# Every fourth value unit of the sparse attention moved from TensorE to VectorE

## The chip, the cores and the metric

The kernel runs on 1 core of one Trainium2 chip. The metric is the time of the whole kernel on the device in microseconds (us). Before the change it took 1844.66 us, the median of 3 runs (1839.91 to 1847.01). Engines are named as the profile names them: PE (TensorE, its weight loads PEld), DVE (VectorE), ACT (ScalarE), POOL (GpSimd), SP (SyncE).

## The reference, cut to what matters

One decoder layer is applied to 256 prompt tokens and to 32 sample tokens (8 requests of 4). Each sample token attends to 256 keys and values that an indexer picked out of a paged cache, with 8 heads of 128. The part that the change touches is the last line:

```python
def sparse_attend(q, k_sel, v_sel, idx, valid, q_pos, rel_bias):
    logits = jnp.einsum('bthd,btkhd->bthk', q, k_sel) * (HEAD_DIM ** -0.5)
    ...
    p = jax.nn.softmax(logits, axis=-1)
    out = jnp.einsum('bthk,btkhd->bthd', p, v_sel)
```

Around it stand the projections of the same layer: all 288 tokens times `w_in` (2048 to 11,264 columns here), the mixing products and the MLP.

## The kernel before, in words

**Units.** The 256 picked rows of a sample token are handled as 64 units (`UNITS`). A unit is one gather by POOL (`gather`, L1650) of 128 rows of 1024 floats, 512 KB: 32 tokens on groups of 4 partitions. The rows land in a ring of 5 buffers `kv` (`RK`); first come the 64 units of keys, which DVE multiplies and reduces to logits (`weigh`, L1387 and L1392), then, after the softmax, the 64 units of values. The new token's own values lie in `vnrep`, its keys in `knrep`.

**A value unit before.** DVE writes the unit's 128x8 probabilities `lg[:, v, :]`, spread over a 0/1 table of 32 tokens, into one of two buffers `sp` (`spread_unit`, L1449, 128x256). PE then multiplies, head by head, 8 times 128x32 by 128x128 (`unit_sum`, L758), and adds everything in bank 6 of PSUM. In the trace a unit's 8 products stand as 16 records.

**What PE does between units.** The value units are threaded through the projection by `w_in`. Its 44 pairs of weight tiles are called periods here: period p is `win_half(p, 0)` and `win_half(p, 1)`, 8 chunks c of 12 products each (L413 to L415, 128x288). The products are kept exact by splitting each weight into a high part VH, cast by ACT (`highs`, L875), and a low part VL, the difference, by POOL (L1636) or, in periods 30 to 37, at every odd chunk by DVE (`lows`, L1382). VH and VL are rings of 4 chunks, so the high part of chunk n waits until PE has used chunk n - 4, and the low part waits for the high one. The value units lie in periods 30 to 37, unit v = 8 (p - 30) + c behind chunk c. PE does them in pairs: behind every odd chunk `values_at` issues unit v - 1 and unit v. In periods 31 to 38 PE also does one head of the prompt's attention: `prompt_logits` at the start (L719, L720), `prompt_turn` for the head before after chunk 3 (L398), `prompt_out` after chunk 7 (L734, L735).

**What DVE does, in program order.** Its program is a loop over periods and chunks (from L1493). At every even c it issues two spreads, v and v + 1, each of which waits until PE has done with the buffer of two units before. Then comes the low part of chunk 8p + c + 3. Then, by period: 30 has the rest of the prompt's top-k (`prompt_top`, MAX8 and MATCH_REPLACE8, L1341 and L1342); 31 and 32 the short convolution (`conv_tile` at c = 2, 3, 6, 7, L1484 to L1488), and 32 ends with a product over 128x2304 (L1515), for which ACT waits; 31 to 37 have `prompt_row` at c = 1 (L1461 to L1468) and `prompt_scale` at c = 5 (L1474 to L1476).

**What POOL does.** For each unit, the low parts that are due, then the gather, which waits until the unit that held the buffer 5 units ago is done (`unit_summed`). SP loads the `w_in` tiles, 4 x 512 KB a period.

Of the kernel before, what the change touches and what calls it, by code (L numbers as in the profile page):

```python
# [5 lines left out]
ALU = mybir.AluOpType  # L6
# [60 lines left out]
NEWKEY = 35  # L67
ACT_UNITS = []


# [46 lines left out]
def build(nc, I, O):  # L117
    with ExitStack() as ctx:
# [142 lines left out]
        def const(name, rows=P):  # L261
# [14 lines left out]
            "win_evac chunk_used vl_pool vl_dve ptf_ready ptw_read newpos_read rbk_ready qn_turned qn_copied q_wide rows_ready oneb_ready oneb_turned oneb_copied "  # L276
            "bias_done bias_copied wh_piece up_ready prod_ready unit_added "
            "pscore_done pscore_relu pscore_acc kp_turned kp_copied sscore_done sscore_relu scomb_done scomb_added "
# [113 lines left out]
        def _(pe):  # L392
# [361 lines left out]

            def unit_sum(ring, rows, first=False):
                for h in range(H):
                    q, c = NS * (h % 4), h // 4 * HD
                    m = pe.matmul(PM[q:q + NS, 6, c:c + HD], sp[:, ring, h, :], rows[:, h * HD:h * HD + HD],  # L758
                                  start=(first and h < 4), stop=False, skip_group_check=True)
                m.then_inc(S["unit_summed"], 1)  # L760

            def v_unit(v):
                n = UNITS + v
                pe.wait_ge(S["sp_ready"], v + 2)
                pe.wait_ge(ks[n % RK], 16 * (n // RK + 1))
                unit_sum((1 + v) % 2, kv[:, n % RK, :])

            def values_at(p, half):
                def after(j):
                    v = UNIT * (p - VP) + 4 * half + j  # L770
                    if v == 0:
                        pe.wait_ge(S["sp_ready"], 1)
                        unit_sum(0, vnrep[:], True)
                    if j % 2 and v < UNITS:
                        v_unit(v - 1)
                        v_unit(v)
                return after

# [53 lines left out]
        def _(act):  # L832
# [271 lines left out]
            for p in range(VP, AP0 + H + 1):  # L1104
                h = p - AP0
                if p == VP + UNITS // UNIT:
                    highs(UNIT * p + 5)
                    act.wait_ge(S["unit_summed"], UNITS + 1)
                    copy(osb, bank(6, 0, 2 * P)).then_inc(S["o_copied"], 1)
# [78 lines left out]
        def _(dve):  # L1188
# [259 lines left out]
            def spread(ring, col):  # L1448
                dve.tensor_tensor(sp[:, ring], const("s32").unsqueeze(1).to_broadcast([P, H, NS]), col, ALU.mult).then_inc(S["sp_ready"], 1)  # L1449

            def spread_unit(v):

                if v:
                    dve.wait_ge(S["unit_summed"], v)
                spread((1 + v) % 2, lg[:, v, :].unsqueeze(2).to_broadcast([P, H, NS]))

# [36 lines left out]
            for p in range(VP, AP0 + H):  # L1493
                for c in range(UNIT):
                    v = UNIT * (p - VP) + c
                    if c % 2 == 0 and v < UNITS:
                        spread_unit(v)
                        spread_unit(v + 1)
                    lows(UNIT * p + c + 4)
                    if p == VP:  # L1500
                        if c < TOPP // 8 - 2:
# [119 lines left out]
        def _(pool):  # L1621
# [17 lines left out]
            def gather(n):  # L1639

                src, u = ("cache_k", n) if n < UNITS else ("cache_v", n - UNITS)
                if RK <= n < UNITS + RK:
                    k, added = n - RK, sum(m <= n - RK for m in ACT_UNITS)
                    if k in ACT_UNITS:
                        pool.wait_ge(S["unit_added"], added)
                    else:
                        pool.wait_ge(S["unit_read"], k + 1 - added + (k > NEWKEY))
                elif n >= UNITS + RK:
                    pool.wait_ge(S["unit_summed"], u - RK + 2)
                pool.indirect_dma_start(out=kv[:, n % RK, :], out_offset=None, in_=I[src],  # L1650
# [129 lines left out]
```

## Time and profile before

| | |
|---|---|
| time, median of 3 runs | 1844.66 us (1839.91 to 1847.01) |
| the profiled execution, its own time | 1839.17 us |
| its span, first to last instruction | 1837.4 us |
| PE busy in the span | 1777.5 us (97%) |
| DVE, ACT, POOL busy | 1035.2, 689.2, 589.1 us |
| mean granted TensorE clock | 0.987 |
| first and last value unit's products on PE | 551.2 and 702.0 us |

The value units of the cache take the stretch from 551 to 702 us. Busy PE is not PE at its peak: records of PE overlap, so the cost of a product is read from one start to the next. "idle before" names what the engine waited for. A busy share near 1 on a second engine in the same window says that this engine may be the one that sets the pace there.

### The profile page before, as it was taken

What the parts mean: (1) busy time and instruction counts of PE and PEld (TensorE: products, weight loads), DVE (VectorE), ACT (ScalarE), POOL (GpSimd) and SP (SyncE); (2) the same over time, 40 slices, a digit from 0 to 9 for tenths busy, and PEclk for the clock granted to TensorE, in tenths of its full rate; (3) what the DMA queues carried; (4) which work ended last, traced back from release to release, by engine and by line L of the source; (5) the groups of instructions that cost most, each with busy time, mean ns of one, the idle gap of its engine ahead of it and who ended that gap; (6) DMA issues with size and microseconds to landing.
All of it is one profiled execution on the core that took longest, in us unless ns stands there. A gap on an engine that the chain in (4) does not pass through costs nothing.

```text
span 1837.4 us, 32490 instructions
## 1 busy us (share of the span) xinstructions
PE 1777.5 (97%) x13691; PEld 1712.5 (93%) x13691; DVE 1035.2 (56%) x1139; ACT 689.2 (38%) x847; POOL 589.1 (32%) x463
## 2 busy tenths in 40 slices
PE   8979999998899999999999999999999999999996
PEld 6946999998888899999999999999999999999996
DVE  5145999779989641155546554454444554455444
ACT  4443444443444455433333332233333332333321
POOL 2812778877877666800133000000000000000131
PEclk9989999999999999999999999999999999999998
DMA  6812555898879995464444454444444444444441
GB/s 235 259 42 70 162 160 188 298 328 279 305 255 319 322 334 173 146 235 161 161 161 159 167 170 166 160 161 163 168 170 162 160 161 165 171 168 160 161 162 72
DMA packets 74786, 349.92 MB, mean 190 GB/s; under 512 B 9902, under 2 KB 12150, under 8 KB 53656
## 3 DMA queue, kind: packets, MB, share of 16 engines
q1 hardware_dynamic: 50496, 270.43, 43.6%
q0 software_dynamic: 19584, 71.31, 10.9%
q10 hardware_dynamic: 4600, 6.67, 1.0%
q8 instruction: 78, 1.28, 0.3%
q14 instruction: 28, 0.23, 0.0%
HBM read 339.45 MB, written 8.80 MB: 190 GB/s over the span
## 4 chain that ended last, share of the span: by engine, by line
PE 85%; DVE 10%; POOL 2%; issue 1%; ACT 1%; DMA 1%; POOLq 0%; ACTq 0%; DVEq 0%
PE PM L433 19%; PE PM L435 18%; PE PM L434 18%; PE PM L413 8%; PE PM L415 7%; PE PM L414 7%; PE PM L398 2%; DVE kv L1387 1%; DVE lg L1392 1%; DVE VL L1382 1%; PE PM L758 1%; POOL VL L1636 1%; PE PM L585 1%; PE PM L594 1%; DVE mask L1281 1%
## 5 line engine op out<-in xcount | busy, mean ns | idle before, releaser
L837 ACT ACTIVATE WH<-wring 128x2048 fp32r<-128x2048 f32 (+1 forms) x163 | 307.3, 1885 | 682.4 <-PE PM L435 678.6
L1527 DVE TENSOR_TENSOR WL<-wring,WH 128x2048 fp32r<-128x2048 f32 x159 | 364.6, 2293 | 340.8 <-ACT WH L837 340.8
L413 PE MATMUL PM<-hH,VH 128*128 128x288 f32 x1408 | 428.6, 304 | 23.4 <-DVE VL L1382 12.3
L1636 POOL TENSOR_TENSOR VL<-wring,VH 128x512 fp32r<-128x512 f32 x292 | 382.4, 1316 | 209.2 <-ACT VH L837 204.8
L414 PE MATMUL PM<-hL,VH 128*128 128x288 f32 x1408 | 418.5, 297 | 0.0
L415 PE MATMUL PM<-hH,VL 128*128 128x288 f32 x1408 | 416.9, 296 | 0.0
L433 PE MATMUL PM<-XH,WH 128*128 128x288 f32 x1280 | 379.2, 296 | 1.5 <-DVE WL L1534 1.5
L433 PE MATMUL PM<-YH,WH 128*128 128x288 f32 x1280 | 378.9, 296 | 0.0
L434 PE MATMUL PM<-YL,WH 128*128 128x288 f32 x1280 | 377.6, 295 | 0.0
L434 PE MATMUL PM<-XL,WH 128*128 128x288 f32 x1280 | 377.6, 295 | 0.0
L435 PE MATMUL PM<-XH,WL 128*128 128x288 f32 x1280 | 376.3, 294 | 0.0
L435 PE MATMUL PM<-YH,WL 128*128 128x288 f32 x1280 | 376.3, 294 | 0.0
L837 ACT ACTIVATE VH<-wring 128x512 fp32r<-128x512 f32 x352 | 221.5, 631 | 354.3 <-PE PM L415 335.3
L1677 POOL TENSOR_TENSOR zB<-xT 128x576 f32<-128x576 f32 x16 | 18.4, 1147 | 968.4 <-DVE xT L1563 786.3
L413 PEld LDWEIGHTS PM<-hH,VH 128*128 128x128 f32 x1408 | 266.9, 190 | 37.3 <-DVE VL L1382 13.5
L415 PEld LDWEIGHTS PM<-hH,VL 128*128 128x128 f32 x1408 | 267.9, 190 | 0.0
L414 PEld LDWEIGHTS PM<-hL,VH 128*128 128x128 f32 x1408 | 267.5, 190 | 0.2
L433 PEld LDWEIGHTS PM<-XH,WH 128*128 128x128 f32 x1280 | 239.8, 187 | 1.8 <-ACT G L916 1.7
L435 PEld LDWEIGHTS PM<-YH,WL 128*128 128x128 f32 x1280 | 241.1, 188 | 0.0
L435 PEld LDWEIGHTS PM<-XH,WL 128*128 128x128 f32 x1280 | 241.1, 188 | 0.0
L434 PEld LDWEIGHTS PM<-XL,WH 128*128 128x128 f32 x1280 | 240.3, 188 | 0.1
L434 PEld LDWEIGHTS PM<-YL,WH 128*128 128x128 f32 x1280 | 240.3, 188 | 0.0
(258 smaller groups left out, 1624.2 us busy)
## 6 DMA issues: line engine op xcount, KB each, us to landing
wring<-w_in SPq DMA_DIRECT2D x176, 512.0 KB
wring<-w_mlp_in SPq DMA_DIRECT2D x64, 1024.0 KB
wring<-w_mlp_out SPq DMA_DIRECT2D x64, 1024.0 KB
wring<-w_o SPq DMA_DIRECT2D x16, 1024.0 KB
wring<-w_pb SPq DMA_DIRECT2D x8, 1024.0 KB
wring<-w_pa SPq DMA_DIRECT2D x8, 1024.0 KB
x_store<-zB SPq DMA_DIRECT2D x1, 2304.0 KB, 8.1
xT<-x_store SPq DMA_DIRECT2D x1, 2304.0 KB, 11.5
```

Of the source, the lines that this page charges most:

```text
L398: return pe.transpose(out, in_, cp[0:n, 0:n])
L413: pe.matmul(out, vh, hH[:, k, :], start=(k == 0), stop=False)
L414: pe.matmul(out, vh, hL[:, k, :], start=False, stop=False)
L415: m = pe.matmul(out, vl, hH[:, k, :], start=False, stop=(k == KT - 1))
L433: pe.matmul(out, wh, rh[:, k0 + k, :], start=(first and k == 0), stop=False)
L434: pe.matmul(out, wh, rl_[:, k0 + k, :], start=False, stop=False)
L435: m = pe.matmul(out, wl, rh[:, k0 + k, :], start=False, stop=(last and k == CK - 1))
L585: m = pe.matmul(PM[r:r + ID, at % 2, 0:rhs.shape[1]], qs2[r:r + ID, b].rearrange("p h t -> p (h t)"), rhs, start=True, stop=True)
L837: return act.activation(out, in_, ACT.Copy, **kw)
L1527: dve.tensor_tensor(WL[:, i % 2], wring[:, i % 2], WH[:, i % 2], ALU.subtract).then_inc(S["wl_ready"], 1)
L1636: pool.tensor_tensor(VL[:, u % 4], r, VH[:, u % 4], ALU.subtract).then_inc(S["vl_pool"], 1)
L1677: m = pool.tensor_tensor(sq2 if w else sacc, x2, x2, ALU.mult)
```

## The change

Of the 64 value units the 16 with v % 4 == 3 (`dve_unit`) are taken from PE. DVE multiplies the gathered rows by their probabilities in place (128x1024, two operands in SBUF) and adds them to `knrep`, whose keys are no longer needed (`add_unit`); the first of them, unit 3, is one multiplication into `knrep`. They stand in DVE's order after the low part of their chunk. Their spread is dropped. One chunk after the last unit PE adds `knrep` to the sum with one more `unit_sum`, whose left side is the 0/1 table itself. The other 48 units no longer go in pairs: PE does each behind its own chunk, and DVE issues one spread for each at its own c. POOL's gather waits for `value_added` where the buffer was held by one of DVE's units. The number of gathers and their bytes stay.

```diff
+def dve_unit(v):
+    return v % 4 == 3
+
+def pe_units(v):
+    return v - v // 4
...
             def v_unit(v):
-                n = UNITS + v
-                pe.wait_ge(S["sp_ready"], v + 2)
+                n, i = UNITS + v, pe_units(v)
+                pe.wait_ge(S["sp_ready"], i + 2)
                 pe.wait_ge(ks[n % RK], 16 * (n // RK + 1))
-                unit_sum((1 + v) % 2, kv[:, n % RK, :])
+                unit_sum(sp[:, (1 + i) % 2], kv[:, n % RK, :])
...
-                    if j % 2 and v < UNITS:
-                        v_unit(v - 1)
+                    if v < UNITS and not dve_unit(v):
                         v_unit(v)
+                    elif v == UNITS:
+                        pe.wait_ge(S["value_added"], UNITS // 4)
+                        unit_sum(const("s32").unsqueeze(1).to_broadcast([P, H, NS]), knrep[:])
...
+            def add_unit(v):
+
+                n = UNITS + v
+                dve.wait_ge(ks[n % RK], 16 * (n // RK + 1))
+                rows = kv[:, n % RK, :].rearrange("p (h d) -> p h d", h=H)
+                acc = knrep[:].rearrange("p (h d) -> p h d", h=H)
+                part = lg[:, v, :].unsqueeze(2).to_broadcast([P, H, HD])
+                if v < 4:
+                    dve.tensor_tensor(acc, rows, part, ALU.mult).then_inc(S["value_added"], 1)
+                else:
+                    step(dve.tensor_tensor(rows, rows, part, ALU.mult))
+                    dve.wait_ge(S["value_added"], v // 4)
+                    dve.tensor_tensor(acc, acc, rows, ALU.add).then_inc(S["value_added"], 1)
...
             for p in range(VP, AP0 + H):
                 for c in range(UNIT):
                     v = UNIT * (p - VP) + c
-                    if c % 2 == 0 and v < UNITS:
+                    if v < UNITS and not dve_unit(v):
                         spread_unit(v)
-                        spread_unit(v + 1)
                     lows(UNIT * p + c + 4)
+                    if v < UNITS and dve_unit(v):
+                        add_unit(v)
...
                 elif n >= UNITS + RK:
-                    pool.wait_ge(S["unit_summed"], u - RK + 2)
+                    if dve_unit(u - RK):
+                        pool.wait_ge(S["value_added"], (u - RK) // 4 + 1)
+                    else:
+                        pool.wait_ge(S["unit_summed"], pe_units(u - RK) + 2)
```

How the instructions stand now, at the two places that matter. The first is DVE at the end of period 32 and the start of period 33. Before, the second convolution tile runs straight into the product over 128x2304 and the pair of spreads for units 24 and 25 (`sp` is the spread, `VL` the low part, `zB` the convolution):

```order
L1484 TENSOR_SCALAR zB<-uv,gcol 128x256 [waits dve_step]
L1485 TENSOR_SCALAR zB<-uv,gcol 128x32
L1487 SCALAR_TENSOR_TENSOR zB<-uv,gcol,zB 128x256 [waits dve_step]
L1488 SCALAR_TENSOR_TENSOR zB<-uv,gcol,zB 128x32
L1487 SCALAR_TENSOR_TENSOR zB<-uv,gcol,zB 128x256 [waits dve_step]
L1488 SCALAR_TENSOR_TENSOR zB<-uv,gcol,zB 128x32
L1515 TENSOR_TENSOR zB<-zB,G 128x2304 [waits win_evac,dve_step]
L1449 TENSOR_TENSOR sp<-cp,lg 128x256 [waits unit_summed] x2
L1382 TENSOR_TENSOR VL<-wring,VH 128x512 [waits vh_ready]
```

In the changed kernel (its line numbers are its own):

```order
L1471 TENSOR_TENSOR kv<-kv,lg 128x1024 [waits rows_in2,dve_step]
L1473 TENSOR_TENSOR knrep<-knrep,kv 128x1024 [waits value_added,dve_step]
L1509 TENSOR_SCALAR zB<-uv,gcol 128x256
L1510 TENSOR_SCALAR zB<-uv,gcol 128x32
L1512 SCALAR_TENSOR_TENSOR zB<-uv,gcol,zB 128x256 [waits dve_step]
L1513 SCALAR_TENSOR_TENSOR zB<-uv,gcol,zB 128x32
L1512 SCALAR_TENSOR_TENSOR zB<-uv,gcol,zB 128x256 [waits dve_step]
L1513 SCALAR_TENSOR_TENSOR zB<-uv,gcol,zB 128x32
L1541 TENSOR_TENSOR zB<-zB,G 128x2304 [waits win_evac,dve_step]
L1459 TENSOR_TENSOR sp<-cp,lg 128x256 [waits unit_summed]
L1392 TENSOR_TENSOR VL<-wring,VH 128x512 [waits vh_ready]
L1459 TENSOR_TENSOR sp<-cp,lg 128x256 [waits unit_summed]
```

Two instructions over 128x1024 (unit 23) now stand ahead of the last tile, and the spreads of units 24 and 25 stand apart, the low part between them.

The second place is PE in period 33, where units 24 and 25 come. Before, the two stand together behind chunk 1:

```order
L413 MATMUL PM<-hH,VH 128x288
L414 MATMUL PM<-hL,VH 128x288
L415 MATMUL PM<-hH,VL 128x288
L758 MATMUL PM<-kv,sp 32x128 [waits rows_in3,sp_ready]
L758 MATMUL PM<-kv,sp 32x128 x7
L758 MATMUL PM<-kv,sp 32x128 [waits rows_in4,sp_ready]
L758 MATMUL PM<-kv,sp 32x128 x7
L413 MATMUL PM<-hH,VH 128x288 [waits vl_pool]
```

In the changed kernel unit 24 stands alone behind chunk 0:

```order
L421 MATMUL PM<-hH,VH 128x288
L422 MATMUL PM<-hL,VH 128x288
L423 MATMUL PM<-hH,VL 128x288
L766 MATMUL PM<-kv,sp 32x128 [waits rows_in3,sp_ready]
L766 MATMUL PM<-kv,sp 32x128 x7
L421 MATMUL PM<-hH,VH 128x288 [waits vl_dve]
L422 MATMUL PM<-hL,VH 128x288
L423 MATMUL PM<-hH,VL 128x288
```

The wait for a spread (`sp_ready`) has moved ahead of chunk 1, which stood in front of it before.

## Rows read from the trace of the kernel before

**Rows 1.** The page: PE and DVE over the whole span, DVE in 40 slices
```profile
PE 1777.5 (97%) x13691; PEld 1712.5 (93%) x13691; DVE 1035.2 (56%) x1139; ACT 689.2 (38%) x847; POOL 589.1 (32%) x463
DVE  5145999779989641155546554454444554455444
```

**Rows 2.** Windows: length, busy PE, PEld, DVE, ACT, POOL, clock, DMA share, GB/s
```profile
550.00:571.00 21.00, 19.77 (x242) 17.76 (x244) 19.86 (x57) 5.59 (x9) 13.14 (x13) 1.00 0.85 280
571.00:592.00 21.00, 21.00 (x273) 19.29 (x274) 19.38 (x44) 11.16 (x17) 16.36 (x15) 1.00 0.98 350
592.00:613.00 21.00, 19.34 (x237) 17.64 (x236) 20.51 (x44) 9.59 (x17) 12.20 (x12) 1.00 0.89 305
655.00:676.00 21.00, 21.00 (x251) 19.44 (x250) 10.37 (x24) 10.64 (x19) 14.03 (x14) 1.00 0.90 322
```

**Rows 3.** Waits from 547 to 705 us: total us, times, longest
```profile
DVE sp L1449 <- PE PM L758: 45.1, 27, 3.2
PE PM L758 <- DVE sp L1449: 2.9, 4, 1.3
```

**Rows 4.** Timeline of PE: start, us, a pair of units and a unit alone
```profile
550.94 0.29 PE L415 MATMUL PM<-hH,VL 128*128 128x288 f32 x1
551.16 1.08 PE L758 MATMUL PM<-kv,sp 128*32 128x128 f32 x32
552.17 0.40 PE L413 MATMUL PM<-hH,VH 128*128 128x288 f32 x1
...
561.02 0.65 PE L758 MATMUL PM<-kv,sp 128*32 128x128 f32 x16 [0.40 <-DVE sp L1449]
561.59 0.40 PE L413 MATMUL PM<-hH,VH 128*128 128x288 f32 x1
```

**Rows 5.** Timeline of PE: the last wait for a spread in each of periods 32 and 33
```profile
599.63 1.08 PE L758 MATMUL PM<-kv,sp 128*32 128x128 f32 x32 [1.28 <-DVE sp L1449]
610.19 1.08 PE L758 MATMUL PM<-kv,sp 128*32 128x128 f32 x32 [0.38 <-DVE sp L1449]
```

**Rows 6.** Timeline of DVE: its first spread, its waits, and the end of period 32
```profile
546.99 0.76 DVE L1449 TENSOR_TENSOR sp<-cp,lg 128x256 f32<-128x256 f32 x2
548.30 0.42 DVE L1449 TENSOR_TENSOR sp<-cp,lg 128x256 f32<-128x256 f32 x1 [0.55 <-PE PM L758]
571.63 0.45 DVE L1449 TENSOR_TENSOR sp<-cp,lg 128x256 f32<-128x256 f32 x1 [0.78 <-PE PM L758]
572.55 0.43 DVE L1449 TENSOR_TENSOR sp<-cp,lg 128x256 f32<-128x256 f32 x1 [0.46 <-PE PM L758]
607.24 2.56 DVE L1515 TENSOR_TENSOR zB<-zB,G 128x2304 f32<-128x2304 f32 x1
609.72 0.75 DVE L1449 TENSOR_TENSOR sp<-cp,lg 128x256 f32<-128x256 f32 x2
610.39 0.69 DVE L1382 TENSOR_TENSOR VL<-wring,VH 128x512 fp32r<-128x512 f32 x1
```

**Rows 7.** The chain that ended last: start, us; two instructions of DVE over 128x1024
```profile
429.54 1.14 DVE kv L1387
430.71 1.22 DVE lg L1392
```

**Rows 8.** Line L1382 (ns min/median/max), and a POOL and a DVE instruction side by side
```profile
L1382 DVE TENSOR_TENSOR VL<-wring,VH x60: 678/685/2052, 327.3 to 693.8; 128x512 fp32r<-128x512 f32 x60
588.47 1.36 POOL L1636 TENSOR_TENSOR VL<-wring,VH 128x512 fp32r<-128x512 f32 x1 [0.95 <-ACT VH L837]
588.60 1.78 DVE L1382 TENSOR_TENSOR VL<-wring,VH 128x512 fp32r<-128x512 f32 x1
```

**Rows 9.** Timeline of PE, a stall before the value units, and the window behind it
```profile
534.04 0.40 PE L413 MATMUL PM<-hH,VH 128*128 128x288 f32 x1 [2.32 <-DVE VL L1382]
536.00:537.00 1.00, 1.00 (x7) 1.00 (x5) 0.96 (x2) 0.42 (x1) 0.12 (x1) 0.50 0.92 332
```

**Rows 10.** The last value unit: POOL issues its gather, PE starts its products
```profile
693.36 0.96 POOL L1650 DMA_INDIRECT kv<-cache_v,offs  x1
701.67 0.64 PE L758 MATMUL PM<-kv,sp 128*32 128x128 f32 x16 [0.18 <-DMA kv<-cache_v,offs]
```

More of the change, by code:

```diff
@@ L276, in build @@
             "win_evac chunk_used vl_pool vl_dve ptf_ready ptw_read newpos_read rbk_ready qn_turned qn_copied q_wide rows_ready oneb_ready oneb_turned oneb_copied "
-            "bias_done bias_copied wh_piece up_ready prod_ready unit_added "
+            "bias_done bias_copied value_added wh_piece up_ready prod_ready unit_added "
             "pscore_done pscore_relu pscore_acc kp_turned kp_copied sscore_done sscore_relu scomb_done scomb_added "
@@ L753, in _, with unit_sum @@
             win_half(VP - 1, 1, sums)
-            def unit_sum(ring, rows, first=False):
+            def unit_sum(part, rows, first=False):
                 for h in range(H):
                     q, c = NS * (h % 4), h // 4 * HD
-                    m = pe.matmul(PM[q:q + NS, 6, c:c + HD], sp[:, ring, h, :], rows[:, h * HD:h * HD + HD],
+                    m = pe.matmul(PM[q:q + NS, 6, c:c + HD], part[:, h, :], rows[:, h * HD:h * HD + HD],
                                   start=(first and h < 4), stop=False, skip_group_check=True)
@@ L772, in after @@
                         pe.wait_ge(S["sp_ready"], 1)
[L773 to L775 removed]
+                        unit_sum(sp[:, 0], vnrep[:], True)
+                    if v < UNITS and not dve_unit(v):
                         v_unit(v)
+                    elif v == UNITS:
+                        pe.wait_ge(S["value_added"], UNITS // 4)
+                        unit_sum(const("s32").unsqueeze(1).to_broadcast([P, H, NS]), knrep[:])
                 return after
@@ L1107, in _ @@
                     highs(UNIT * p + 5)
-                    act.wait_ge(S["unit_summed"], UNITS + 1)
+                    act.wait_ge(S["unit_summed"], pe_units(UNITS) + 2)
                     copy(osb, bank(6, 0, 2 * P)).then_inc(S["o_copied"], 1)
@@ L1449, in spread @@
                 dve.tensor_tensor(sp[:, ring], const("s32").unsqueeze(1).to_broadcast([P, H, NS]), col, ALU.mult).then_inc(S["sp_ready"], 1)
+            def add_unit(v):
[10 more added lines that the diff above has]
+                    dve.tensor_tensor(acc, acc, rows, ALU.add).then_inc(S["value_added"], 1)
             def spread_unit(v):
-                if v:
-                    dve.wait_ge(S["unit_summed"], v)
-                spread((1 + v) % 2, lg[:, v, :].unsqueeze(2).to_broadcast([P, H, NS]))
+                i = pe_units(v)
+                if i:
+                    dve.wait_ge(S["unit_summed"], i)
+                spread((1 + i) % 2, lg[:, v, :].unsqueeze(2).to_broadcast([P, H, NS]))
             def prompt_row(h):
```

## The prediction

> **What bounds the kernel now.** I read the page first. PE is busy for 97% of the span, so a change that takes products from it looks like a gain at once; but the 40 slices show DVE at 9 tenths in two of the slices in which the value units run, and at 4 or less behind them [rows 1]. So I read that stretch by windows. From 550 to 613 us, which is periods 30 to 32, DVE is busy for 59.8 of 63 us. From 655 to 676 it is busy for 10.4 of 21, and there PE is the engine without a gap [rows 2]. The waits say the same: over the whole stretch DVE waited 45 us for PE's unit sums, but four times PE waited for a spread, 2.9 us in all [rows 3], and all four lie ahead of 611 us (at 561, 566, 600 and 610 us; the last two are [rows 5]). The reader is to see two regimes: up to about 610 us DVE, with the top-k or the convolution beside the low parts, sets the pace and PE is barely behind it; from there on PE sets it. The change adds work to DVE in both.
>
> **What PE saves.** A pair of units costs PE 552.17 - 550.94 = 1.23 us from the last projection product to the next, less 0.13, the pitch of a projection product: 1.10 us. A unit alone runs from 561.02 to 561.59, 0.57 us, plus 0.09 to begin it: 0.66 us, not half a pair [rows 4]. Before there are 32 pairs, 35.2 us. Now there are 47 units alone (31.0), unit 0 right behind the new token's sum (0.44, half a pair without the switch), and the closing sum over the accumulator (0.66): 32.1 us. So 15 unit sums fewer are worth only 3.1 us, since one by one they pay the switch more often.
>
> **What DVE pays up to the end of period 32.** The nearest row for an instruction over 128x1024 is L1387, 1.17 us from its start to the next, the semaphore between them included [rows 7]. The 128x2304 product gives 2.48 us for 2304 elements [rows 6], 1.10 for 1024, so 1.10 and 1.17 are the bounds, and I take 1.17 since the new ones too wait in between. Units 3, 7, 11, 15, 19 and 23 make 1 + 5 x 2 = 11 of them: 12.9 us. Six spreads go, at 0.34 each (two from 609.72 to 610.39): 2.0. DVE's own idle time between its first spread and the end of period 32 is 0.55 + 0.78 + 0.46 = 1.8 us [rows 6], and all of it can be filled. Net 12.9 - 2.0 - 1.8 = **9.1 us** later at the spread of unit 24, which now comes at 609.7. Nothing covers it: PE already waited there [rows 5].
>
> **What POOL adds.** POOL's low part and DVE's do not run side by side: POOL's begins at 588.47 and takes 1.36 us, DVE's begins at 588.60 and takes 1.78 instead of its median 0.685; the longest is 2.05 [rows 8]. In periods 30 to 32 nine of POOL's 12 low parts lengthen a DVE instruction by 1.0 to 1.3 us like this, three fall on MAX8, reductions or idle time and do not. The new instructions read both operands from SBUF, as the lengthened ones do, and fill such gaps. Between 0 and all three (3.3 us) I take one: **+1.1 us**. The Trainium skill, "GPSIMD Engine Reference", section "Key points", says that GpSimd shares its SBUF interfaces with VectorE and contends with instructions that have two SBUF inputs. By it every new multiplication and addition is exposed, and the sum would go by the upper bound, 2.2 us more; the trace agrees that such pairs lengthen each other, by the 1.1 us of the row.
>
> **What the new order adds.** Before, at the end of period 32 PE did chunks 0 and 1 of period 33 and then waited for the spreads of 24 and 25. Now it waits for the spread of 24 with chunk 1 still to do. A chunk is 12 products at 0.133, **+1.6 us**. Inside the DVE-bound stretch the order also costs DVE something: the low part at c = 6 needs chunk 5, which PE now does only after the spread of c = 4. That can make DVE wait up to 1 us in periods 31 and 32, bounds 0 and 2; I take 0, since POOL's interference usually delays DVE more.
>
> **The clock.** A stall of PE of 2.32 us is followed by a stretch at 0.50, the lower level of 1.2 GHz [rows 9]; its 14 products there came 0.24 us apart and not 0.133, 1.5 us. Now DVE has, between the spreads of 22 and 24, a low part, two convolution tiles, unit 23 and the 128x2304 product, some 11 us, against 5.5 us of PE's work: PE stalls for over 4 us. Stalls inside the DVE-bound stretch are free even at half clock, the last is not. Bounds 0 and 2.4; **+1.5 us**.
>
> **What comes back after period 32.** PE sets the pace again. In period 33 three pairs (3.30) become four units alone (2.64), -0.66; in 34 to 37 16 pairs (17.60) become 24 alone (15.84), -1.76; the closing sum is +0.66; the wait of 0.18 for the last unit's rows goes. Together **-2.0 us**, or -1.0 if pairs next to the prompt's products were cheaper than 1.10. DVE's 20 instructions there have 10 us idle in 21, so they cost nothing, as long as the rows have come.
>
> **POOL's and the DMA queues.** As many gathers, as many bytes. DVE's units hold their buffers for less time where DVE runs ahead, so the waits of POOL move but none is added, in the first three periods even with a slower pace for the queues. Later this is not safe (second rival).
>
> **Sum:** 9.1 + 1.1 + 1.6 + 1.5 - 2.0 = +11.3 us, say +11. Against the profiled execution, 1839.17, that is 1850. The median of the three runs is 1844.66, 5.5 us above it; the mean of all four times is 1842.7, and I set the forecast on that: **1854 us**. What this kernel's measurement can tell from no change is about 0.5%, 9.2 us.
>
> **Rival 1, on the other side: DVE finds the room.** POOL's low parts lengthen nine DVE instructions by 1.1, 10 us in all. If the new instructions, or the changed moments of POOL, make these meetings rarer, or if VL rows come earlier because one spread and not two stands ahead of each low part, the 11 us of work find their place. It decides from the point where over 9 us of DVE time are freed. Then PE's saving counts: 3.1, its four waits for spreads 2.9, and the stall for a low part at its start near 549 us, at most 1.1: down to -7.1, so 1835.6 on the mean, and with half the room 1842. For it: PE is the busiest engine, and the spreads get less tightly bound to it. Against it: DVE's work there is fixed, and nothing in the change moves POOL's moments off it. Chance 0.14.
>
> **Rival 2: the rows come too late for DVE.** The last unit's gather is issued at 693.36 and PE starts with it at 701.67 after waiting [rows 10]: 8.3 us with the DMA engines at 0.9 to 0.98 [rows 2]. DVE asks for its unit two chunks earlier than PE did. From the gather's issue to that moment I count 6 us in periods 33 to 37 (three chunks 4.8, two units 1.3, half a microsecond of the prompt's products, 1.5 for ACT's and DVE's parts, less 2.1 for POOL's low part and its turn), so DVE would sit up to 2.3 us at each of 10 units, its two instructions 2.3 more, then the next spread. PE has some 7 us of other work meanwhile, so it just about fits; if not, each of the 10 costs PE up to 1 us. Half of that gives +16, 1859; all of it +21, 1864. Chance 0.16.
>
> **That the change doesn't do what it says** is excluded by the order of instructions: the sums and spreads are gone where they should be, the additions are there.
>
> **How the numbers follow.** The forecast's mechanism, DVE as the bound up to period 32, has 0.70, with its own range of +4 to +17: the low end with products at 1.10, no meeting with POOL, no low clock; the high end with three meetings, two waits of 1 us, 2.4 for the clock and -1.0. About 0.65 of it lies above +9.2. Slower by over 0.5%: 0.70 x 0.65 + 0.15 of rival 2 = 0.61. Faster by over 0.5% needs more than -9.2, which no sum here gives; 0.03 for what I don't see. The rest, 0.36, is within 0.5%. The range 1845 to 1864 holds +2 to +21 on the mean of 1842.7, and leaves out most of rival 1.
>
> **What would show it.** Right: DVE over 0.95 busy from 550 to about 620, with 11 instructions of 1.1 to 1.3 us (some over 2); several PE waits for a spread, the longest, over 3 us, just before unit 24, which starts 9 to 12 us later than 610.2; a low clock behind it; no wait for a spread from period 34 on; periods 34 to 37 some 0.4 us shorter each. Wrong: PE without such waits (rival 1), or waits of DVE for rows and of PE for spreads behind 630 us (rival 2), or lone units at half the cost of a pair.

## The result and the profile after

| | before | after |
|---|---|---|
| time, median of 4 runs each | 1842.93 us (1839.91 to 1847.01) | 1862.05 us (1859.36 to 1864.48) |
| ratio, 95% interval | | 1.0102 [1.0076, 1.0128] |
| the profiled execution, its own time | 1839.17 us | 1864.48 us |
| its span | 1837.4 us | 1862.7 us |
| mean granted TensorE clock | 0.987 | 0.978 |

The kernel is slower by 19 us. The forecast was +11 us, 1854, so the sign and the stage are right and the size is short by 8 us, just inside the range. The range reaches that far only because the second rival stretched it; the forecast's own mechanism had +4 to +17.

The page of the kernel after, PE and DVE over the whole span and DVE in 40 slices:

```profile
PE 1788.3 (96%) x13451; PEld 1713.7 (92%) x13451; DVE 1075.9 (58%) x1154; ACT 688.4 (37%) x847; POOL 599.9 (32%) x463
DVE  5134999779989875136545654445444454455444
```

DVE has 40.7 us more of work than in [rows 1]. PE issues 240 records fewer and is still busy 10.8 us longer: the products at half clock are longer.

Windows of the kernel after, with the columns of [rows 2]:

```profile
550.00:571.00 21.00, 17.24 (x194) 15.17 (x192) 18.73 (x52) 6.88 (x10) 11.60 (x10) 1.00 0.70 234
571.00:592.00 21.00, 16.11 (x164) 13.93 (x163) 19.82 (x37) 7.12 (x13) 15.24 (x11) 0.92 0.80 266
592.00:613.00 21.00, 18.45 (x179) 15.95 (x177) 18.10 (x35) 9.41 (x16) 12.23 (x10) 0.92 0.72 244
613.00:634.00 21.00, 14.46 (x125) 12.45 (x126) 17.44 (x34) 4.62 (x7) 9.10 (x8) 0.81 0.66 203
655.00:676.00 21.00, 21.00 (x231) 18.44 (x230) 15.61 (x24) 11.56 (x19) 15.69 (x14) 1.00 0.91 316
```

Up to 634 us PE now has gaps in every window, 17.7 us in the four together against 2.9 in the first three windows of [rows 2], and the clock falls. The surprise is DVE: it should have become denser than before and it is less dense, 18.1 and 17.4 of 21. So DVE waits too, and the waits of the kernel after say for what: first from the start of the value units to the spread of unit 24 (552 to 632 us), then over the whole stretch (547 to 725 us); each line is the total in us, the number of times and the longest:

```profile
PE PM L766 <- DVE sp L1459: 14.7, 7, 4.7
DVE VL L1392 <- ACT VH L847: 6.3, 2, 3.1
...
DVE VL L1392 <- ACT VH L847: 18.0, 11, 3.1
PE PM L766 <- DVE sp L1459: 17.7, 8, 4.7
DVE kv L1471 <- DMA kv<-cache_v,offs: 11.6, 4, 4.8
```

PE waits for spreads for 17.7 us where it was 2.9 [rows 3], and DVE, which before had waited in this stretch for PE's sums only, waits twice over 3 us for a high part. That is new and stood in no term of my sum at its real size. (The later waits of DVE, behind 632 us, lie where PE has no gap.)

**Where the 19 us are.** I measure three lengths in each trace: from the first spread to the end of the 128x2304 product on DVE (which is the spread of unit 24), from the first spread to the last product with `w_in` ("the stage"), and the rest. Before they are 62.8, 237.1 and 1053.3 us; after 79.2, 255.8 and 1054.2. The stage is **18.7 us** longer and the rest stays as it was within 0.9 us. The two profiled executions differ by 25.3 us of span because in this one the code ahead of the first spread, which the change doesn't touch, took 552.7 us and not 547.0; of that more below.

DVE in the kernel after, its timeline (start, us, instruction, what it waited for) with the first spread, two of its units, the two waits and the spread of unit 24:

```profile
552.69 0.76 DVE L1459 TENSOR_TENSOR sp<-cp,lg 128x256 f32<-128x256 f32 x2
571.26 1.22 DVE L1471 TENSOR_TENSOR kv<-kv,lg 128x1024 f32<-128x1024 f32 x1
572.51 2.19 DVE L1473 TENSOR_TENSOR knrep<-knrep,kv 128x1024 f32<-128x1024 f32 x1
588.95 0.43 DVE L1459 TENSOR_TENSOR sp<-cp,lg 128x256 f32<-128x256 f32 x1
594.45 0.69 DVE L1392 TENSOR_TENSOR VL<-wring,VH 128x512 fp32r<-128x512 f32 x1 [3.15 <-ACT VH L847]
610.24 1.23 DVE L1471 TENSOR_TENSOR kv<-kv,lg 128x1024 f32<-128x1024 f32 x1
611.50 1.23 DVE L1473 TENSOR_TENSOR knrep<-knrep,kv 128x1024 f32<-128x1024 f32 x1
621.52 0.69 DVE L1392 TENSOR_TENSOR VL<-wring,VH 128x512 fp32r<-128x512 f32 x1 [3.14 <-ACT VH L847]
631.77 0.42 DVE L1459 TENSOR_TENSOR sp<-cp,lg 128x256 f32<-128x256 f32 x1
```

From first spread to unit 24's it is 631.77 - 552.69 = 79.08 us, against 609.72 - 546.99 = 62.73 in [rows 6]: **+16.35**.

PE in the kernel after, from its stall ahead of unit 12 on, with the high part that ACT makes behind it, then the stalls ahead of units 20 and 24:

```profile
589.43 1.08 PE L766 MATMUL PM<-kv,sp 128*32 128x128 f32 x16 [4.54 <-DVE sp L1459]
590.44 0.61 PE L421 MATMUL PM<-hH,VH 128*128 128x288 f32 x1
590.85 0.44 PE L422 MATMUL PM<-hL,VH 128*128 128x288 f32 x1
591.09 0.44 PE L423 MATMUL PM<-hH,VL 128*128 128x288 f32 x1
...
593.62 1.08 PE L766 MATMUL PM<-kv,sp 128*32 128x128 f32 x16
593.79 0.63 ACT L847 ACTIVATE VH<-wring 128x512 fp32r<-128x512 f32 x1 [8.17 <-PE PM L423]
...
616.50 1.08 PE L766 MATMUL PM<-kv,sp 128*32 128x128 f32 x16 [4.71 <-DVE sp L1459]
...
632.24 0.65 PE L766 MATMUL PM<-kv,sp 128*32 128x128 f32 x16 [3.04 <-DVE sp L1459]
...
636.65 0.40 PE L421 MATMUL PM<-hH,VH 128*128 128x288 f32 x1
```

And the clock behind each of the three, in windows of the same kernel:

```profile
588.00:594.00 6.00, 4.57 (x36) 3.86 (x40) 3.23 (x8) 0.21 (x1) 1.83 (x2) 0.54 0.76 249
...
616.00:622.00 6.00, 5.50 (x45) 4.39 (x46) 2.80 (x8) 0.63 (x1) 0.98 (x1) 0.50 0.73 226
...
634.00:636.00 2.00, 2.00 (x11) 1.72 (x10) 1.97 (x4) 0.00 (x0) 1.77 (x2) 0.50 0.71 238
```

Read the three views together for period 31. The spread of unit 12 (588.95) is late. PE has stood still for 4.54 us; when it starts, the clock has fallen to its lower level, 1.2 GHz, and the products of chunk 5 come 0.24 us apart and not 0.133. They end at 593.7. ACT starts the high part that goes into chunk 5's place in the ring at 593.79, and DVE, which stands at the low part of the same chunk, sits until 594.45. DVE was the engine that set the pace, so each microsecond of this wait moves everything behind it, unit 24 too. The same happens in period 32, where PE stood still for 4.71 us and DVE waits 3.14. It is a loop: DVE late, PE stalls, clock falls, chunk 5 late, DVE later.

### The profile page after: what moved, and what is told of

Its sections match the earlier page's. It is cut to its first block, busy times and chain, and to the rows that moved or that the text cites. A ratio compares the mean times of both kernels' runs of the same rounds, so it can differ in the third digit from the quotient of the medians.

```text
span 1862.7 us, 32031 instructions
## 1 busy us (share of the span) xinstructions
PE 1788.3 (96%) x13451; PEld 1713.7 (92%) x13451; DVE 1075.9 (58%) x1154; ACT 688.4 (37%) x847; POOL 599.9 (32%) x463
## 4 chain that ended last, share of the span: by engine, by line
PE 84%; DVE 11%; POOL 2%; ACT 1%; issue 1%; DMA 1%; POOLq 0%; ACTq 0%; DVEq 0%
PE PM L441 19%; PE PM L443 18%; PE PM L442 18%; PE PM L421 8%; PE PM L422 7%; PE PM L423 7%; PE PM L406 2%; DVE kv L1397 1%; DVE lg L1402 1%; DVE VL L1392 1%; POOL VL L1662 1%; PE PM L593 1%; PE PM L766 1%; PE PM L602 1%; DVE knrep L1473 1%
## 5 line engine op out<-in xcount | busy, mean ns | idle before, releaser
L1662 POOL TENSOR_TENSOR VL<-wring,VH 128x512 fp32r<-128x512 f32 x292 | 386.4, 1330 | 215.8 <-ACT VH L847 213.6
L421 PE MATMUL PM<-hH,VH 128*128 128x288 f32 x1408 | 434.6, 309 | 22.1 <-DVE VL L1392 11.1
## 6 DMA issues: line engine op xcount, KB each, us to landing
xT<-x_store SPq DMA_DIRECT2D x1, 2304.0 KB, 11.1
```

Of the source, the lines that this page charges most:

```text
L421: pe.matmul(out, vh, hH[:, k, :], start=(k == 0), stop=False)
L1662: pool.tensor_tensor(VL[:, u % 4], r, VH[:, u % 4], ALU.subtract).then_inc(S["vl_pool"], 1)
```

## Theories and experiments

- **Theory A:** what DVE takes over up to the end of period 32 is the cost, lengthened by its two waits; what it takes over behind that is free.
- **Theory B:** the loss comes from rows that land too late for DVE, behind period 32 (the second rival).
- **Theory C:** the order, units one by one and not in pairs, is the main cost, wherever the sums are done.
- **Theory D:** the low clock costs nothing inside the stretch that DVE sets, as the prediction says; the two waits come from the order alone.

All results in one table. "to 2304" is the first spread to the end of the 128x2304 product; "stage" is the first spread to the last product with `w_in`, both as the difference to the kernel before; the ratio is to runs of the kernel before on the same chip.

| kernel | to 2304 | stage | median, us | ratio [95%] |
|---|---|---|---|---|
| after | +16.4 | +18.7 | 1862.05 | 1.0102 [1.0076, 1.0128] |
| e1_single | -0.1 | +7.1 | 1847.67 | 1.0045 [1.0026, 1.0063] |
| e2_late | -0.6 | +1.9 | 1845.80 | 1.0028 [1.0013, 1.0043] |
| e3_early | +18.7 | +20.2 | 1859.24 | 1.0092 [1.0068, 1.0116] |
| e6_late_pairs | -0.6 | -4.5 | 1838.68 | 0.9985 [0.9968, 1.0001] |
| e12_late_pairs_again | -0.6 | -3.7 | 1836.71 | 0.9974 [0.9964, 0.9985] |
| e4_warm | +14.7 | +16.4 | 1859.56 | 1.0095 [1.0072, 1.0118] |
| e5_conv_first | +12.9 | +16.1 | 1855.31 | 1.0078 [1.0056, 1.0100] |
| e11_warm_first | +10.2 | +11.1 | 1855.11 | 1.0073 [1.0053, 1.0093] |
| e7_no_sum | +11.4 | +15.9 | 1856.33 | 1.0078 [1.0055, 1.0101] |
| e10_pool_small | +3.7 | +6.0 | 1848.53 | 1.0032 [1.0020, 1.0044] |
| e9_late_half | -0.6 | +14.9 | 1854.28 | 1.0064 [1.0047, 1.0081] |
| e9b_late_3of8 | -0.6 | +2.6 | 1847.41 | 1.0031 [1.0018, 1.0044] |

Measured by medians, several runs lie outside the range that Theory A gave them before they ran: e1_single (+8.3 us), e2_late (+6.4, which is in Theory B's range), e6_late_pairs (-0.7), e4_warm (+19.9, in Theory D's range), e7_no_sum (+16.7) and e9b_late_3of8 (+4.8), and e10_pool_small below it (+5.9). The code ahead of the first spread scatters by over 5 us (the end of the next section), so the readings below rest on lengths inside a trace, one trace a kernel.

The medians are over 4 runs for after, e3, e4, e5, e7, e9 and e11, and over 6 to 11 for the others. Those of the kernel before were 1839.36 (with e1, e2, e3, e6), 1839.66 (e4, e5, e7), 1842.66 (e9, e9b, e10, e11) and 1841.55 (e12).

### The early units, the late ones, the order alone

A common edit lets each unit be given to DVE or PE (`dve_unit`) and stand alone or in pairs (`paired`); the counts of the semaphores follow.

```diff
-                    if v < UNITS and not dve_unit(v):
-                        v_unit(v)
+                    if v < UNITS and (j % 2 or not paired(v)):
+                        for u in range(v - paired(v), v + 1):
+                            if not dve_unit(u):
+                                v_unit(u)
...
-                    if v < UNITS and not dve_unit(v):
-                        spread_unit(v)
+                    if v < UNITS and not (paired(v) and c % 2):
+                        for u in range(v, v + 1 + paired(v)):
+                            if not dve_unit(u):
+                                spread_unit(u)
```

**e1_single** gives DVE nothing and keeps the units one by one:

```diff
 def dve_unit(v):
-    return v % 4 == 3
+    return False
...
+def paired(v):
+    return False
```

> The order one by one without any unit on VectorE: all 64 units are summed by TensorE, each behind its own chunk. Theory A (VectorE's extra work up to the end of period 32 is the cost): the order alone costs TensorE 40 units at 0.66 against 20 pairs at 1.10 in periods 33 to 37, 4.4 us, and about 1.6 us for the wait that stands one chunk earlier; VectorE's idle 1.8 us may absorb some: +4 to +7 us against the kernel before. Theory C (the order is the main cost, through waits of VectorE for chunks that TensorE does late): +12 to +20 us, with VectorE waits for high parts of over 2 us in periods 31 and 32. Theory B (late rows) expects no more than A.

Stage +7.1 and a ratio of 1.0045: the order alone costs, but not the 18.7. Nothing is lost up to the end of period 32; it all comes behind it, where PE sets the pace and pays the switch to a unit 40 times and not 20. By the prices of [rows 4] a period of eight lone units costs 8 x 0.66 - 4 x 1.10 = 0.9 us more than one of four pairs, 4.4 in the five periods behind unit 24. Measured are 20.5 us a period against 19.2. The missing 0.4 us a period lies in the chunk behind a unit. Here is one in the kernel after, its first three products:

```profile
655.65 0.40 PE L421 MATMUL PM<-hH,VH 128*128 128x288 f32 x1
655.89 0.29 PE L422 MATMUL PM<-hL,VH 128*128 128x288 f32 x1
656.02 0.29 PE L423 MATMUL PM<-hH,VL 128*128 128x288 f32 x1
```

The first product takes 0.24 us to the next start and not 0.13. In periods 34 to 36 a chunk takes 1.57 us from its first start to its last when a unit stands just ahead of it, and 1.47 in the kernel before when nothing does. So a pair costs 1.20 us and a lone unit 0.76, and 8 x 0.76 - 4 x 1.20 = 1.3 is what a period became longer. [rows 4] stop at the first product's start, and the prices of the prediction, 1.10 and 0.66, are 0.1 short for each switch.

**e2_late** gives DVE the ten units behind period 32 (singles there, pairs ahead of it); **e3_early** the six ahead of it (singles there, pairs behind):

```diff
-    return v % 4 == 3
+    return v % 4 == 3 and v >= 24
...
+def paired(v):
+    return v < 24
```

```diff
-    return v % 4 == 3
+    return v % 4 == 3 and v < 24
...
+def paired(v):
+    return v >= 24
```

> VectorE takes only units 27, 31, ... 63 (10 units, from period 33 on); units 0 to 23 go in pairs on TensorE as before, units from 24 on as in the changed kernel. Theory A: nothing is added where VectorE sets the pace, so the time is that of before less 2.0 us (-0.66 - 1.76 - 0.18 + 0.66), between -4 and +2 us. Theory B (VectorE's waits for late rows, 11.6 us in four waits, cost time): +4 to +10 us. Theory C: +1.6 at unit 24 and no more.

> VectorE takes only units 3, 7, ... 23 (6 units, up to period 32), units from 24 on go in pairs on TensorE as before. Theory A: nearly all of the cost stays: +16 to +21 us against before. Theory B: the late rows are gone, so +5 to +12 us.

The six early units alone cost +20.2 in the stage, more than the whole change; the ten late ones with their singles +1.9. That settles the place: Theory A, against B and C. The waits of e3_early from 550 to 633 us, the one for unit 24's spread included:

```profile
PE PM L774 <- DVE sp L1469: 17.4, 6, 4.3
DVE VL L1402 <- ACT VH L857: 7.8, 4, 3.1
```

PE's stalls are as long as in the kernel after (17.7 there), DVE's waits for high parts somewhat longer (6.3 there). e2_late missed its forecast of -2 by 4: PE meets the spread of unit 24 with chunk 1 still to do, a wait of 2.4 us, as the term "what the new order adds" has it. Behind it periods 34 to 37 take 19.0 to 19.1 us each, less than before (19.2, the last 19.6), so in its stage nothing is lost to late rows, though its median fell into Theory B's range.

### Late units in pairs: faster than before

**e6_late_pairs** is e2_late with pairs everywhere, so that of every second pair one unit is left on PE (`paired` returns True). **e12_late_pairs_again** is the same kernel, in more runs.

> As e2_late, but TensorE's remaining units go in pairs wherever two stand together: units 0 and 1 of each four behind chunk 1, unit 2 alone behind chunk 3, unit 3 on VectorE. Theory A: 10 times 2.20 becomes 1.10 + 0.66, -4.4, closing sum +0.66, so -3.7 us, between -6 and -1 us: the version that should beat both kernels. Theory B: VectorE waits for rows, and TensorE for its spreads: 0 to +8 us.

> The kernel of e6_late_pairs once more, in five rounds, to see whether it lies below the kernel before. Theory A (what VectorE takes over behind the 128x2304 product costs nothing, and what PE is spared there comes back as time) expects a ratio between 0.997 and 0.9995 to the kernel before, from the stage, which was 4.5 us shorter, and the earlier ten runs, 0.9985 [0.9968, 1.0001]; Theory D (the earlier gain was scatter of the code ahead of the first spread) expects a ratio of 1.000 or above.

Stage -4.5 and -3.7; ratios 0.9985 [0.9968, 1.0001] and 0.9974 [0.9964, 0.9985]. The second interval leaves out 1: this version beats the kernel before by some 4 us, and the changed one by over 20. It works out from the prices of [rows 4]: ten pairs become one lone unit each, 10 x (1.10 - 0.66) = 4.4, less the closing sum 0.66: 3.7. (With 1.20 and 0.76 the difference is the same, since as many switches stay.) The waits of e12 behind unit 24 (615 to 735 us) and its window:

```profile
DVE kv L1481 <- DMA kv<-cache_v,offs: 12.0, 6, 3.6
...
PE PM L774 <- DVE sp L1469: 1.2, 2, 0.8
```

```profile
657.00:678.00 21.00, 21.00 (x237) 19.24 (x230) 16.93 (x25) 11.08 (x20) 16.82 (x14) 1.00 0.95 346
```

DVE waits 12 us for rows, as much as in the kernel after, and in the window PE has no gap; from 615 to 735 us PE itself waited for rows once, 0.4 us. Late rows cost next to nothing here, against Theory B.

### The two waits: clock or order

**e4_warm** puts idle products into PE's stream ahead of units 12, 20 and 24, so that it doesn't stand still there:

```diff
+                    if v in (12, 20, 24):
+                        if v > 12:
+                            pe.wait_ge(S["pt_copied"], 1)
+                        for i in range(18 if v == 24 else 28):
+                            pe.matmul(bank(5, 0, TOK), hH[:, 0, 0:P], hH[:, 0, :], start=True, stop=True)
```

**e5_conv_first** puts a convolution tile ahead of the low part that waits, not behind it. **e11_warm_first** has both edits.

```diff
+                    if VP < p < VP + 3 and c == 6:
+                        conv_tile(4 * (p - VP - 1) + 2)
...
-                    elif p < VP + 3 and c in (2, 3, 6, 7):
+                    elif p < VP + 3 and c in (2, 3, 7):
```

> The changed kernel with 28 products of 128x288 without use (3.7 us at full clock) ahead of units 12 and 20 and 18 (2.4 us) ahead of unit 24, where TensorE stood still for 4.5, 4.7 and 3.0 us. They add work to TensorE and leave the dependences. Theory A (the stall lets the clock fall, at the low clock chunk 5 comes late, and VectorE waits 3.15 us for its high part in periods 31 and 32, so the loss is passed on to VectorE's chain): clock 1.00 there, the two waits at about 1 us, and no low clock behind unit 24: 4 to 7 us less than the changed kernel, that is +12 to +15 us against before. Theory D (the waits are the order's alone and the clock costs nothing): the time of the changed kernel, +17 to +21 us, or a little more.

> The changed kernel, but in periods 31 and 32 VectorE does the convolution tile of chunk 6 ahead of the low part of chunk 6, for whose high part it waited 3.15 us. Theory A: the tile takes 2 to 2.4 us and covers most of the wait, twice: 4 to 5 us less than the changed kernel, +13 to +16 us against before, waits left of about 1 us. If the waits were no part of VectorE's critical chain: no change, +17 to +21 us.

> e4 and e5 together: the filler products and the convolution tile ahead of the low part of chunk 6. Theory A': both take from the same two waits of 3.15 us, so they don't add up in full: the waits vanish (e4 alone and e5 alone left 1.3 each), VectorE's chain up to the end of period 32 becomes 5 to 6.5 us shorter than in the changed kernel, and that end comes 73 to 74.5 us behind the first spread; the time is +12 to +15 us against before. What is left of it (10 to 11 us of VectorE) is then the new instructions and their meetings with POOL alone.

The window of the stall ahead of unit 12 in e4_warm, and then DVE's waits for a high part in it:

```profile
588.00:594.00 6.00, 5.16 (x72) 4.37 (x72) 4.55 (x14) 0.90 (x2) 2.60 (x3) 1.00 0.88 285
```

```profile
592.03 0.69 DVE L1397 TENSOR_TENSOR VL<-wring,VH 128x512 fp32r<-128x512 f32 x1 [1.31 <-ACT VH L852]
606.08 0.69 DVE L1397 TENSOR_TENSOR VL<-wring,VH 128x512 fp32r<-128x512 f32 x1 [1.74 <-ACT VH L852]
619.20 0.69 DVE L1397 TENSOR_TENSOR VL<-wring,VH 128x512 fp32r<-128x512 f32 x1 [1.32 <-ACT VH L852]
```

With the clock at 1.00 the two waits fall from 3.15 and 3.14 to 1.31 and 1.32. A chunk at full clock is 12 x 0.11 us shorter than at half, 1.3, and the switches ahead of and behind it give the rest. So 1.8 us of each wait was the clock (against Theory D), and the 1.3 that stay at full clock I put down to the order. But a third wait appears, 1.74, so the stage gained only 2.3, and the expectation of 4 to 7 us less was missed. The third wait lies behind a stall for which this kernel has no idle products, ahead of unit 16 (1.34 us in the kernel after):

```profile
601.36 0.99 PE L766 MATMUL PM<-kv,sp 128*32 128x128 f32 x16 [3.13 <-DVE sp L1464]
```

The clock from 600 to 608 us is 0.79: the same loop, at another place. And e10_pool_small (below), which has no idle products, shows both sizes in one kernel: 2.62 us in period 31, with the clock at 0.83 from 580 to 590 us, and 1.32 in period 32 at a clock of 1.00. In e5_conv_first the clock stays low (0.50 from 583 to 589 us), but the tile, 1.9 us long, now fills 1.8 us of each wait, and the length to 2304 falls by 3.5:

```profile
589.17 0.69 DVE L1392 TENSOR_TENSOR VL<-wring,VH 128x512 fp32r<-128x512 f32 x1 [1.36 <-ACT VH L847]
614.49 0.69 DVE L1392 TENSOR_TENSOR VL<-wring,VH 128x512 fp32r<-128x512 f32 x1 [1.36 <-ACT VH L847]
```

With both edits no wait of DVE is left up to the product over 128x2304; the only line of waits on PE or DVE in e11_warm_first up to there is

```profile
PE PM L766 <- DVE sp L1464: 6.8, 7, 2.9
```

and the length is +10.2 us over before, against +16.4 in the kernel after. That is 6.2 for the 6.3 us of waits: each microsecond that DVE waited had moved everything behind it. And +10.2 is what the prediction had for DVE's own work, 9.1 + 1.1.

### What DVE's work itself costs

**e7_no_sum** leaves out the five early additions (`v < 24` for `v < 4`, so that units 7 to 23 overwrite the sum and its result is not the kernel's).

> The changed kernel without the additions of units 7, 11, 15, 19 and 23: each of these is a multiplication straight into the accumulator, so what the units before gave is lost. Five instructions over 128x1024 fewer on VectorE up to period 32. Theory A: five times 1.15 to 2.1 us (four of them met POOL's low part and took 2.2 us) less: 6 to 10 us less than the changed kernel, +9 to +13 us against before. If the cost were a fixed one per unit (waits, order): under 3 us less.

Five pitches of addition are 4 x 2.12 + 1.15 = 9.6 us less of work, and the length to 2304 fell by 4.9 only, less than the 6 to 10 expected. Of the other 4.7, 1.6 went into longer waits for high parts (7.9 us against 6.3). The remaining 3.1 is about what the additions had met of POOL (3.8), and it now falls on other instructions: all that DVE's instructions took above their usual length up to the 128x2304 product is 10.8 us in this kernel and 11.4 in the kernel after. The two longest waits:

```profile
576.18 0.69 DVE L1392 TENSOR_TENSOR VL<-wring,VH 128x512 fp32r<-128x512 f32 x1 [2.29 <-ACT VH L847]
...
594.70 0.69 DVE L1392 TENSOR_TENSOR VL<-wring,VH 128x512 fp32r<-128x512 f32 x1 [3.15 <-ACT VH L847]
```

So a microsecond of work less on DVE was worth only half a microsecond here: part of it turns into a wait for PE's chunks.

**e10_pool_small** keeps all of DVE's work and cuts POOL's twelve low parts of periods 30 to 32 to two elements in each of the 128 partitions, so that most of these low parts are left out:

```diff
+                        lo, hi = VL[:, u % 4], VH[:, u % 4]
+                        if UNIT * VP + 4 <= u < UNIT * (VP + 3) + 4:
+                            lo, r, hi = lo[:, 0:1, 0:2], r[:, 0:1, 0:2], hi[:, 0:1, 0:2]
```

> The changed kernel, but POOL's 12 low parts of periods 30 to 32 cover only 2 elements a partition, so most of the low parts of the even chunks there are left out. VectorE's program is untouched. Theory A (POOL's subtractions and VectorE's instructions with two SBUF operands take turns): about ten meetings of 1.0 to 1.6 us vanish, VectorE gets to the end of period 32 6 to 11 us earlier, +8 to +14 us against before. If the two engines did not disturb each other: +17 to +21 us as the changed kernel.

The length to 2304 falls by 12.7 us, of which 1.4 is less waiting for high parts (4.9 us for 6.3). One of its units, not lengthened any more:

```profile
576.59 1.23 DVE L1471 TENSOR_TENSOR kv<-kv,lg 128x1024 f32<-128x1024 f32 x1
577.85 1.23 DVE L1473 TENSOR_TENSOR knrep<-knrep,kv 128x1024 f32<-128x1024 f32 x1
```

The other 11.3 us are POOL's: each of its twelve low parts costs DVE about a microsecond. The rows say the same: in this stretch the kernel after has 11 instructions of DVE that took longer than usual, 11.4 us together, and e10_pool_small has none.

### How far the late part can be taken

**e9_late_half** gives DVE every second unit behind period 32 (`v % 2 == 1 and v >= 24`), **e9b_late_3of8** three of eight (`v % 8 in (3, 5, 7) and v >= 24`), both in the pairs' order; of e9_late_half every unit left on PE stands alone.

> From period 33 on VectorE takes every odd unit (20 of 40), TensorE each even one alone. TensorE: 20 times 0.66 instead of the 10 times 1.76 of e6, 4.4 us less still. VectorE was busy 17.4 of 21 us there in e6 and gets two instructions more of 1.15 to 2.2 us for each of 10 units, less 0.34 a spread: over 21 of 21. Theory A (the engine that is fullest sets the pace): VectorE becomes the bound there too, so +3 to +12 us against before, with TensorE waiting for spreads and for low parts behind period 33. If VectorE had room left, -9 to -6 us.

> Units 3, 5 and 7 of each eight on VectorE from period 33 on (15 of 40). TensorE saves 2.2 us against e6. VectorE comes to 19 to 20.5 of 21 us, the DMA engines stood at 0.94 to 0.96 in e6. Theory A: no gain over e6 that can be seen, -4 to +3 us against before, since VectorE and the rows' arrival are both close to full. If only TensorE counts: -7 to -5 us.

Both lose against e6_late_pairs. PE of e9_late_half waits for spreads again, here behind 620 us:

```profile
PE PM L774 <- DVE sp L1469: 16.0, 7, 3.4
```

In e9_late_half DVE is busy 57.2 us of the 63 from 630 to 693 us, and PE 53.7. So with four of eight DVE comes close to setting the pace again. But rows come late too: DVE waits 8.4 us for them in e9_late_half, and in e9b_late_3of8 7.1, while PE itself waits 5.7 us for spreads and 3.2 for rows. How much of the two losses is DVE's work and how much the rows these runs don't tell apart. Of the three shares tried, two of eight is the only one that gains.

## Why the prediction fell short

Step by step, against the traces:

- **What bounds the kernel: right.** Two regimes with the border at unit 24; DVE sets the pace up to it. All of the loss came from there (e3_early against e2_late).
- **DVE's own work, 9.1, and POOL's part, 1.1: right together.** The 11 instructions took 17.2 us in pitches, 3.8 of it from four additions of 2.19 us that met a low part of POOL. Without these meetings it is 13.4 (forecast 12.9). The spreads gave 2.0 and the idle time 1.8, as said. What meets POOL in the new instructions has mostly moved from other ones: 16.35 - 6.3 of waits = 10.05, so by this difference all meetings together added 0.45, where I took 1.1. Counted row by row, what DVE's instructions took above their usual length is 10.5 us before and 11.4 after, 1.0 more. (Before, ten of POOL's twelve low parts lengthened an instruction, by 0.5 to 1.4 us, and not nine by 1.0 to 1.3 as the prediction read.) Sum 10.05 against 10.2, and e11_warm_first, without the waits, shows 10.2.
- **DVE's waits for chunk 5: the step that failed.** The prediction saw the mechanism ("the low part at c = 6 needs chunk 5, which PE now does only after the spread of c = 4"), bounded it by 0 and 2 and took 0, "since POOL's interference usually delays DVE more". It was 3.15 + 3.14 = 6.3 us, three times the upper bound. The sentence that hid it is the one on the clock: "Stalls inside the DVE-bound stretch are free even at half clock". They are free only while nothing on DVE waits for PE. Here PE's chunk 5 feeds back into DVE by ACT's high part, and half clock made up 1.8 of each 3.15 us (e4_warm). The prediction named both facts, in two places, and didn't multiply them.
- **Order and clock at unit 24, 1.6 + 1.5 = 3.1: right.** From the first spread to chunk 2 of period 33 it is 83.96 us on PE, where it was 64.21: +19.75. Less the 16.35 of DVE that is 3.4.
- **What comes back, -2.0: half of it.** Behind chunk 2 the stage gave back 1.0 us, the lower bound named, but not for the reason named with it (cheaper pairs). A unit alone does take 0.57 us from its first record to the next product (566.12 to 566.69 in the kernel after), but each switch costs 0.1 us more in the chunk behind it (e1_single). With 1.20 and 0.76 the same sum is -0.56 - 0.96 + 0.76 - 0.18 = -0.9. Periods 34 to 36 take 19.0 us each and not 19.2, where 0.4 less was foretold.
- **Sum:** 16.35 + 3.4 - 1.0 = 18.7. Forecast 11.3 for the same. Of the 7.4 missing, 6.3 is the failed step and 1.0 what did not come back. The mechanism's own range, +4 to +17, does not hold the measured +19; that the time lies in the printed range is owed to rival 2, whose mechanism did not come true, and is luck. The low end of +4 doesn't follow from the terms named with it either: 12.1 - 2.0 - 1.8 + 1.6 - 2.0 is 7.9.
- **The signs:** PE's long waits for spreads, the 11 instructions and the low clock behind the last stall came as said. DVE over 0.95 busy did not: it was 0.89, 0.94 and 0.86 in the first three windows, since it waited itself. And the longest stall was not the one ahead of unit 24 (3.04 us) but those ahead of units 12 and 20 (4.54 and 4.71).
- **Rival 1 (room on DVE): no.** The meetings with POOL did not get rarer. e10_pool_small frees 12.7 us of DVE, beyond the 9 that the rival asked for, and the kernel is still slower than before by 6 us in the stage, so the point that the rival named was too low as well: the waits for high parts and the price of lone units stood outside of it.
- **Rival 2 (late rows): the waits are there, the price is not.** DVE waited four times, 11.6 us, less often than the ten times I had worked out but up to 4.8 us and not 2.3, and PE's cover of "some 7 us" held; the only trace on PE is 0.31 us ahead of the closing sum.

**What stays open.** The code ahead of the first spread is the same in all these kernels and took from 546.8 to 552.7 us in the profiled executions (before 547.0, after 552.7, e12 552.6). Where it took longer, the clock was lower in early stretches: 0.70 in the kernel after from 20 to 40 us and 0.91 from 100 to 200, where it was 0.84 and 0.95 before. The kernel before alone scattered from 1838.0 to 1845.3 us over 21 runs. Scatter of this size can make medians and stages differ by up to 5 us (e2_late: +6.4 in the median, +1.9 in the stage), and it is why I rest on stages. Whether part of it belongs to a kernel and not to an execution wasn't settled. Nor was it shown why the chunk behind a unit starts 0.1 us slower, or that the 1.3 us of wait left at full clock are the order's alone; the order by itself makes such waits (five in e1_single up to the 128x2304 product, of 0.3 to 2.1 us, at a clock of 1.00).

## What to carry to other kernels

Work that is moved to an engine with "free" time is free only where that engine doesn't set the pace: ten of these sixteen units were worth -4 us, the other six +20. When an engine that sets the pace makes another one stall, look whether the stalled engine feeds anything back to the first, at the low clock; the stall is then not free. And small units that are spliced into a long stream on PE pay for each switch: split a pair only if more than the switch is gained.

## What the runs showed of the hardware

**DVE beside POOL.** An instruction of DVE that reads two operands from SBUF and meets POOL's subtraction takes about 1 us longer (0.2 to 1.6 in this stretch of the two kernels, most by 1.0 to 1.1), of whatever size it is: the addition over 1024 elements 2.19 for 1.22, the low part over 512 2.05 for 0.685 [rows 8]. POOL's takes longer too, 1.62 for 1.30. Two TENSOR_SCALAR instructions of the convolution, which read a tensor and a column of `gcol`, were lengthened too in the kernel before, 1.37 for 0.35 and 1.26 for 0.23. But the products of the key units, one operand in SBUF and one in PSUM, are never lengthened, though 51 of the 64 run beside a low part of POOL. Line L1387 in the kernel before (ns min/median/max), and one meeting there:

```profile
L1387 DVE TENSOR_TENSOR kv<-kv,PM x64: 1205/1211/1220, 315.4 to 529.5; 128x1024 f32<-128x1024 f32 x64
```

```profile
443.99 1.21 DVE L1387 TENSOR_TENSOR kv<-kv,PM 128x1024 f32<-128x1024 f32 x1
...
444.91 1.30 POOL L1636 TENSOR_TENSOR VL<-wring,VH 128x512 fp32r<-128x512 f32 x1
445.24 1.22 DVE L1392 TENSOR_REDUCE lg<-kv 128x8 f32<-128x1024 f32 x1
```

Against it the kernel after, POOL beside a value unit:

```profile
572.00 1.62 POOL L1662 TENSOR_TENSOR VL<-wring,VH 128x512 fp32r<-128x512 f32 x1 [1.36 <-ACT VH L847]
```

The multiplication at 571.26 that was running when POOL began kept its 1.22 us, and the addition behind it, at 572.51, took 2.19. This is the contention of which the Trainium skill, "GPSIMD Engine Reference", section "Key points", speaks: among the cases it names are instructions with two SBUF inputs. The traces agree, and put the price at about 1 us for each low part (11.3 us for twelve in e10_pool_small). So in these traces the kind of the second operand, not the size, decides whether such work on DVE meets POOL.

**The clock.** Stalls of 4.54 and 4.71 us of PE were followed by windows at 0.54 and 0.50. With idle products in the gap the window of the same stall stood at 1.00 (e4_warm), and still the stage gained only 2.3 us. Keeping the clock up is worth what waits for the products at the low clock, and no more.
